# A hybrid decoder block on eight cores: token-major q, k and v, weights issued first, and an order of work written by a planner

## The chip, the cores and the metric

One Trainium2 chip, eight cores. Each core runs the same program on 2048 of the 16,384 tokens (batch 2, 8192 tokens each; four cores per sequence) and reads the 128 tokens ahead of its own, the halo. There is no exchange between cores. The metric is device microseconds of the slowest core.

## What is computed

```python
h = rms_norm(x, norm_gain)
pool_u, pool_z, q, k, v, attn_z, gate_logits = split(h @ w_in)
pooled = causal_multiscale_pool(pool_u)
pooled = einsum('bsgc,gcd->bsgd', pooled, pool_w) * pool_scale
pool_branch = (pooled * silu(pool_z)) @ w_branch_pool
q, k = apply_rope(q, cos, sin), apply_rope(k, cos, sin)
o = sliding_window_gqa_with_sinks(q, k, v, attn_sinks)
attn_branch = (o * silu(attn_z)) @ w_branch_attn
gates = sigmoid(gate_logits)
merged = gates[0] * pool_branch + gates[1] * attn_branch
out = rms_norm(x + merged @ w_out, final_gain)
```

The model width is 1024. w_in has 4352 columns: k and v 128 each, pooling input 512, q 512, attention gate z 512, pooling gate 512, merge gates g0 and g1 1024 each. There are 8 query heads of 64 on 2 key heads, a window of 128 tokens (each block of 128 queries sees its own and the previous key block), and pooling windows of 2, 4, 8 and 16 tokens over four groups of 128 channels. All weights are float32 in HBM and are cast to bf16 by the DMA that loads them.

## The kernel before

A core works on four supertiles of 512 tokens (`s` = 0 to 3), each of four tiles of 128 (`t`). Four kinds of stage are written as generators that yield between steps:

- `stage_a1` (line 539): per tile load x on SP, square and sum on ScalarE, two small POOL steps for the root, scale on ScalarE, eight transposes on TensorE (line 334), eviction with the gain on VectorE (line 337) into hT, which is channel-major. Then v per tile (line 384, tokens on partitions) and k by `fm_chunk` (line 349, channels on partitions, 512 tokens).
- `stage_a2` (line 590): four q chunks by `fm_chunk`. Rotation is done channel-major: ScalarE copies the chunk to SBUF (line 358), a float32 matmul with a permutation matrix swaps the halves (line 366), and three VectorE passes multiply and add (lines 368, 371, 373). It ends with the first pooling group.
- `stage_b` (line 610): attention and pooling. Per tile and key head: two score matmuls against the previous and the own key block (line 430), exponential (434), mask (440), eight value matmuls (450); the z gate (395), the quotient on VectorE (457 to 466), transposes back (477). Pooling per group: matmul, running sums on POOL (496, 502), the mean on VectorE (510), the group matmul (532), the gate.
- `stage_m` (line 649): eight chunks of two gate products, the two branch products (666, 671), two VectorE passes (674, 678), one POOL addition into mT (682). `stage_o` (line 688): per tile a reload of x into one of two buffers `ro`, 16 matmuls (710), residual (720), norm, scaling (693), store issued from POOL (699).

The order of every engine is the order in which the functions call `op`, fixed when the program is built. `Sched.op` derives the semaphore waits from the buffers read and written. `drive` (line 730) steps several generators in turn: first supertile 0's A stages, then its B stage with A of supertile 1, then B of `s + 1` with M of `s`, then A of `s + 2` with O of `s`, and at the end M and O of supertile 3 alone. Weights are issued from POOL (line 251) in the order k and v, pooling input, q, z, then the pooling matrices and gate after the halo tile's norm, and the rest (`weights_late`, line 282: both branch matrices, g0, g1, w_out) after supertile 0's A stages. x and the rotation tables are issued from SP (line 248).

## Time and profile before

| what | us |
|---|---|
| runs: lowest, median, highest of 3 | 498.89, 501.15, 526.73 |
| profiled execution: span on its slowest core | 498.1 |
| spans of the eight cores | 494.2 to 498.1 |
| first branch matmul (line 666) of supertile 0 | 125.2 |
| last matmul ends | 479.4 |

No time beside the span is given for the profiled execution; the lowest run is 0.8 us above the span. PE is TensorE's matmuls, PEld its weight loads (they lie beside matmuls), DVE is VectorE, ACT ScalarE, POOL GpSimd, SP the queue that issues loads. Matmuls overlap in the pipeline, so one of 512 columns has a row duration of 379 ns while eight in a row take 1.73 us in the chain. In the chain of waits each piece is what the next one waited for, followed back from the last instruction. KB and MB of a DMA are what it writes; of weights it reads twice that.

### The profile page before, as it was taken

To read this page: it belongs to the slowest core of one execution; us is meant where nothing else is said; L and a number is where in the kernel's file an instruction comes from. 1 tells how busy PE (TensorE), PEld (TensorE's weight loads), DVE (VectorE), ACT (ScalarE), POOL (GpSimd) and SP (SyncE) were. 2 spreads that over 40 slices of the span, in tenths; PEclk is the share of its full clock that TensorE was granted. 3 is DMA by queue.
4 is the path that set the end of the run, shared out by engine and by line. 5 is a ranking of instruction groups with operands and counts; after the bars stand their busy time and mean duration, and the time that the engine had idled before them with its cause. 6 is when DMAs were issued, how large, how long until landed. Compare 5 with 4: busy or idle time off the path is not lost.

```text
span 498.1 us, 7123 instructions; the slowest of 8 cores (494.2 to 498.1 us)
## 1 busy us (share of the span) xinstructions
PE 425.2 (85%) x2322; PEld 196.1 (39%) x2322; DVE 248.7 (50%) x351; ACT 176.8 (35%) x283; POOL 141.3 (28%) x202
## 2 busy tenths in 40 slices
PE   0086789879999998999999989999999877999840
PEld 0062344333444444444444444444444333444320
DVE  1041666766566626584666446654544454322233
ACT  2431555523473325323654243332433222212010
POOL 5200342511355222222345232214142511232121
PEclk9997899999999999999999999999999997999895
DMA  8999499998031000541040002420000014200042
GB/s 169 243 228 200 64 180 178 164 170 153 1 118 52 2 0 2 185 160 37 2 170 0 2 0 94 161 86 0 1 1 2 2 70 182 86 0 1 0 154 100
DMA packets 18772, 42.57 MB, mean 85 GB/s; under 512 B 1328, under 2 KB 7088, under 8 KB 18736
## 3 DMA queue, kind: packets, MB, share of 16 engines
q0 software_dynamic: 11824, 21.63, 22.1%
q1 hardware_dynamic: 6912, 20.49, 12.7%
q8 instruction: 19, 0.31, 0.3%
q14 instruction: 17, 0.14, 0.1%
HBM read 46.97 MB, written 8.39 MB: 111 GB/s over the span
## 4 chain that ended last, share of the span: by engine, by line
PE 70%; DMA 10%; DVE 7%; issue 5%; POOL 4%; ACT 2%; DVEq 0%; ACTq 0%; POOLq 0%; SPq 0%
PE ps L349 38%; DMA sb_w_in<-w_in_l 8%; PE ps L710 8%; PE ps L666 6%; PE ps L671 6%; PE ps L395 4%; PE ps L430 3%; PE ps L366 3%; PE ps L450 1%; DMA sb_ro<-x_c 1%; DMA out_c<-sb_ro 1%; DVE sb_ro L693 1%; POOL sb_mT L682 1%; PE ps L532 1%; DVE sb_qkf L371 1%
## 5 line engine op out<-in xcount | busy, mean ns | idle before, releaser
L349 PE MATMUL ps<-sb_hT,sb_w_in 128*128 128x512 bf16 (+1 forms) x968 | 220.5, 377 | 4.0 <-DMA sb_w_in<-w_in_l 4.0
L349 PEld LDWEIGHTS ps<-sb_hT,sb_w_in 128*128 128x128 bf16 x968 | 90.9, 99 | 115.6 <-issue 21.3
L682 POOL TENSOR_TENSOR sb_mT<-sb_sg 128x512 bf16<-128x512 f32 x32 | 42.6, 1330 | 140.2 <-DVE sb_sg L678 108.0
L710 PE MATMUL ps<-sb_w_out,sb_mT 128*128 128x512 bf16 x256 | 63.0, 399 | 8.9 <-POOL sb_mT L682 3.7
L674 DVE SCALAR_TENSOR_TENSOR sb_sg<-sb_sg,ps 128x512 f32<-128x512 f32 x32 | 21.9, 683 | 48.9 <-PE ps L666 48.9
L655 ACT ACTIVATE sb_sg<-ps 128x512 f32<-128x512 f32 x32 | 19.1, 596 | 73.4 <-POOL sb_mT L682 44.7
L440 DVE TENSOR_TENSOR sb_PT<-sb_PT,sb_msk 128x1024 bf16<-128x1024 bf16 x32 | 26.7, 833 | 34.4 <-ACT sb_PT L434 34.3
L301 ACT ACTIVATE sb_sg<-sb_ro 128x1024 bf16<-128x1024 f32 x16 | 16.9, 1057 | 71.6 <-DVE sb_ro L720 65.8
L710 PEld LDWEIGHTS ps<-sb_w_out,sb_mT 128*128 128x128 bf16 x256 | 25.4, 102 | 41.2 <-issue 17.7
L434 ACT ACTIVATE sb_PT<-ps 128x1024 bf16<-128x1024 f32 x32 | 32.6, 1020 | 13.2 <-PE ps L430 13.1
L303 POOL TENSOR_SCALAR sb_st<-sb_st 128x1 f32<-128x1 f32 x33 | 6.6, 199 | 103.9 <-ACT sb_sg L301 56.4
L693 DVE SCALAR_TENSOR_TENSOR sb_ro<-sb_ro,sb_st,sb_fg 128x1024 f32<-128x1024 f32 x16 | 20.5, 1283 | 28.4 <-POOL sb_st L306 27.0
L334 PE MATMUL ps<-sb_idb,sb_xs 128*128 128x128 bf16 x136 | 12.1, 245 | 26.1 <-ACT sb_xs L324 25.9
L666 PE MATMUL ps<-sb_gpT,sb_w_bp 128*128 128x512 bf16 x128 | 32.9, 379 | 0.0
L671 PE MATMUL ps<-sb_goT,sb_w_ba 128*128 128x512 bf16 x128 | 32.8, 379 | 0.0
L395 PE MATMUL ps<-sb_w_in,sb_hT 128*128 128x512 bf16 x128 | 30.4, 380 | 0.0
L337 DVE TENSOR_TENSOR sb_hT<-ps,sb_cst 128x1024 bf16<-128x1024 bf16 x17 | 20.3, 1219 | 19.5 <-PE ps L334 14.9
L720 DVE SCALAR_TENSOR_TENSOR sb_ro<-ps,sb_ro 128x1024 f32<-128x1024 f32 x16 | 19.5, 1222 | 20.1 <-PE ps L710 12.4
L660 ACT ACTIVATE sb_sg<-ps 128x512 f32<-128x512 f32 x32 | 19.1, 597 | 26.9 <-PE ps L349 20.3
L678 DVE SCALAR_TENSOR_TENSOR sb_sg<-sb_sg,ps 128x512 f32<-128x512 f32 x32 | 21.9, 684 | 3.2 <-PE ps L671 1.9
L489 ACT ACTIVATE sb_pu<-ps 128x512 f32<-128x512 f32 x16 | 9.5, 595 | 34.9 <-PE ps L349 29.1
L334 PEld LDWEIGHTS ps<-sb_idb,sb_xs 128*128 128x128 bf16 x136 | 9.6, 109 | 30.5 <-issue 29.7
(80 smaller groups left out, 460.0 us busy)
## 6 DMA issues: line engine op xcount, KB each, us to landing
sb_ro<-x_c SPq DMA_DIRECT2D x20, 512.0 KB, 3.7
out_c<-sb_ro POOLq DMA_DIRECT2D x16, 512.0 KB, 3.0
sb_xa<-x_c SPq DMA_DIRECT2D x12, 512.0 KB, 5.4
sb_w_in<-w_in_l POOLq DMA_DIRECT2D x4, 1024.0 KB, 42.4
sb_w_in<-w_in_l POOLq DMA_DIRECT2D x2, 2048.0 KB, 37.8
sb_w_out<-w_out_l POOLq DMA_DIRECT2D x1, 2048.0 KB, 55.6
sb_cs<-cosT SPq DMA_DIRECT2D x4, 256.0 KB, 4.4
sb_sn<-sinT SPq DMA_DIRECT2D x4, 256.0 KB, 4.8
```

Source lines behind the costliest of these rows:

```text
L334: op("pe", lambda e, kc=kc: e.transpose(out=tp[:, kc * 128:(kc + 1) * 128], in_=xs[xsi][:, kc * 128:(kc + 1) * 128], identity=idb[:, :]), ...
L349: op("pe", lambda e, kc=kc: e.matmul(bank(bk, n), lhsT=w_in[:, kc, c0:c0 + 128], rhs=hT[hi][:, kc, 0:n], start=(kc == 0), stop=(kc == 7)), ...
L395: op("pe", lambda e, kc=kc: e.matmul(bank(bz), lhsT=hT[hi][:, kc, t * 128:(t + 1) * 128], rhs=w_in[:, kc, C_Z:C_Z + 512], start=(kc == 0), ...
L434: op("act", lambda e: e.activation(out=PT[pti][:, :, :, :].rearrange("p a j q -> p (a j q)"), in_=S2, func=AF.Exp, scale=0.125), reads=[b_ ...
L440: op("dve", lambda e: e.tensor_tensor(out=PT[pti][:, :, :, :], in0=PT[pti][:, :, :, :], in1=mpair, op=ALU.mult), reads=[b_PT[pti], b_msk], ...
L666: op("pe", lambda e, kc=kc, bp=bp, oc=oc: e.matmul(bank(bp), lhsT=w_bp[:, kc, oc * 128:(oc + 1) * 128], rhs=gpT[hi][:, kc, :], start=(kc = ...
L671: op("pe", lambda e, kc=kc, ba=ba, oc=oc: e.matmul(bank(ba), lhsT=w_ba[:, kc, oc * 128:(oc + 1) * 128], rhs=goT[hi][:, kc, :], start=(kc = ...
L674: op("dve", lambda e, bp=bp: e.scalar_tensor_tensor(out=sg0[:, :], in0=sg0[:, :], scalar=1.0, in1=bank(bp), op0=ALU.add, op1=ALU.mult), re ...
L678: op("dve", lambda e, ba=ba: e.scalar_tensor_tensor(out=sg1[:, :], in0=sg1[:, :], scalar=1.0, in1=bank(ba), op0=ALU.add, op1=ALU.mult), re ...
L682: op("pool", lambda e, oc=oc: e.tensor_tensor(out=mT[:, oc, :], in0=sg0[:, :], in1=sg1[:, :], op=ALU.add), reads=[b_sg0, b_sg1], writes=[b ...
L693: op("dve", lambda e: e.scalar_tensor_tensor(out=ro[ri][:, :], in0=ro[ri][:, :], scalar=st[:, i:i + 1], in1=fg[:, :], op0=ALU.mult, op1=AL ...
L710: op("pe", lambda e, kc=kc, half=half, yb=yb, t=t: e.matmul(bank(yb + half), lhsT=mT[:, kc, t * 128:(t + 1) * 128], rhs=w_out[:, kc, half ...
```

## The change

The program is written anew around the same arithmetic. `Plan` holds tasks: engine, assumed duration, key, what is read and written. `Plan.order` plays them through in a model of time: whenever an engine is free it takes the ready task with the lowest key whose buffers can be had from their rings; DMAs share an assumed 300 GB/s equally among the queues that have work. Tasks are then emitted in the order of their modelled starts, so each engine's order is again fixed when the program is built; waits are derived as before.

- q, k and v are made with tokens on partitions: per tile eight matmuls of 256 columns (k and v) and eight of 512 (q) into two PSUM banks. VectorE multiplies 640 columns by the cosine, by the sine with halves swapped by the access pattern, copies v and adds; five transposes bring q and k to channel-major, ScalarE evicts them. The float32 permutation matmuls go.
- Scores: per tile and key block, the two key heads' matmuls follow one another (partitions 0 to 63, then 64 to 127); before, one head's two key blocks did.
- The w_in groups are tensors of their own, each row contiguous in HBM. All 13 weight DMAs come first on POOL, in the order kv, q, pooling input, z, pooling matrices, pooling gate, w_branch_pool, g0 first half, w_branch_attn, g1 first half, the second halves, w_out. Tables are issued from ScalarE and kept whole in SBUF.
- x and the output rows share one ring of four buffers; probabilities have three; the pooling input, rotary and gate buffers one slot each; two slots hold hT (the halo tile takes one of them while it lives). Stores are issued from SP instead of POOL.
- The halo's pooling input is 16 columns per matmul instead of 128. The scratch area of GpSimd's DMAs is set to 4096 bytes.

```diff
+NX, NPT = 4, 3
+NDS = {"sp": 24, "pool": 20, "act": 6}
+WGROUPS = (("kv", 0, 256), ("q", 768, 512), ("pu", 256, 512), ("z", 1280, 512), ("pz", 1792, 512),
+           ("g0a", 2304, 512), ("g1a", 3328, 512), ("g0b", 2816, 512), ("g1b", 3840, 512))
...
+    AFTER = {"pe": 0.25, "act": 0.12, "dve": 0.12, "pool": 0.15, "sp": 2.0}
+    RATE = 300e3
...
+        while done < len(self.tasks):
+            moved = True
+            while moved:
+                moved = False
+                for e, lst in ready.items():
+                    if busy[e] > now + 1e-9:
+                        continue
+                    for t in sorted(lst, key=lambda t: (t.key, t.n)):
+                        if place(t):
+                            lst.remove(t)
+                            t.start = now
+                            out.append(t)
+                            busy[e] = now + t.us
+                            if t.nbytes:
+                                flows[e].append([t, t.nbytes])
+                            else:
+                                events.append((now + t.us + self.AFTER[e], t.n, t))
+                            events.append((now + t.us, -1, None))
+                            moved = True
+                            break
...
+                rate = self.RATE / len(act)
...
+    nc = bass.Bass("TRN2", target_bir_lowering=False, dynamic_dma_scratch_size=4096)
...
+        R_x = ring("x", NX, [128, D], F32)
+        R_xs = ring("xs", 2, [128, D], BF16)
+        R_hT = ring("hT", 2, [128, 8, W], BF16, 4)
...
+        R_qa = ring("qa", 1, [128, 640], F32)
+        R_qb = ring("qb", 1, [128, 640], F32)
+        R_qr = ring("qr", 2, [128, 640], BF16)
+        R_qT = ring("qT", 2, [128, 4, W], BF16, 4)
+        R_PT = ring("PT", NPT, [128, 2, 4, 128], BF16)
+        R_sz = ring("sz", 1, [128, 512], F32)
...
+        R_pu = ring("pu", 1, [128, 16 + W], F32)
+        R_pp = ring("pp", 2, [128, 16 + W], F32)
+        R_po = ring("po", 2, [128, W], BF16)
+        R_sp = ring("sp", 1, [128, W], F32)
+        R_sg = ring("sg", 2, [128, W], F32)
+        R_mT = ring("mT", 1, [128, 8, W], BF16, 8)
...
+        def wload(label, key, dst, src, wr, nbytes):
+            P.add(label, "pool", 0.95, key,
+                  lambda: op("pool", lambda e: e.dma_start(out=dst, in_=src, max_dma_last_dim=8192),
+                             writes=wr.b(), dma=True), wr=[wr], nbytes=nbytes)
+        load("ld_id", -990, lambda: tl(V_c0)[:, 0:128], idr_d[:, :], [V_c0], 65536, "act")
+        load("ld_cst", -989, cst[:, :], cst_d[:, :], [V_cst], 43520, "act")
+        load("ld_cos", -988, cosb[:, :, :], cos_d[:, :, :], [V_cos], 278528, "act")
+        load("ld_sin", -987, sinb[:, :, :], sin_d[:, :, :], [V_sin], 557056, "act")
+        load("ld_msk", -986, lambda: tl(V_c1)[:, 0:512], msk_d[:, :], [V_c1], 262144, "act")
...
+        order = ["kv", "q", "pu", "z", "pw", "pz", "bp", "g0a", "ba", "g1a", "g0b", "g1b", "out"]
...
+                wload("ld_" + k, -1000 + i, wt[k][:, :, :].rearrange("p k c -> p (k c)"),
+                      w_d[k][:, :, :].rearrange("p k c -> p (k c)"), V_w[k], 128 * 8 * width[k] * 4)
...
+            load("ldx" + lb, key - 8, lambda: tl(x)[:, :], x_rows(n), [x], 524288)
...
+            P.add("kv" + lb, "pe", 0.88, key + 1,
+                  lambda: mm_group(qk, 256, 8, lhs, lambda kc: wt["kv"][:, kc, :], hv.b(t) + V_w["kv"].b(), 1),
+                  rd=[(hv, t), V_w["kv"]], wr=[(qk, 1)])
+            if not halo:
+                P.add("q" + lb, "pe", 1.73, key + 1.5,
+                      lambda: mm_group(qk, 512, 8, lhs, lambda kc: wt["q"][:, kc, :], hv.b(t) + V_w["q"].b(), 0),
+                      rd=[(hv, t), V_w["q"]], wr=[(qk, 0)])
...
+                op("dve", lambda e: e.tensor_tensor(out=tl(qa)[:, lo:640].rearrange("p (h d) -> p h d", d=32),
+                                                    in0=src.rearrange("p (h d) -> p h d", d=32),
+                                                    in1=cosb[:, n, :].unsqueeze(1).to_broadcast([128, 2 * nh, 32]),
+                                                    op=ALU.mult), reads=rb + V_cos.b(), writes=qa.b())
+                op("dve", lambda e: e.tensor_tensor(
+                    out=tl(qb)[:, lo:640].rearrange("p (h a d) -> p h a d", a=2, d=32),
+                    in0=src.rearrange("p (h a d) -> p h a d", a=2, d=32)[:, :, ::-1, :],
+                    in1=sinb[:, n, :].rearrange("p (a d) -> p a d", a=2).unsqueeze(1).to_broadcast([128, nh, 2, 32]),
+                    op=ALU.mult), reads=rb + V_sin.b(), writes=qb.b())
+                op("dve", lambda e: e.tensor_copy(out=vA[:, sl, :, 0:64],
+                                                  in_=bank(qk, 1)[:, 128:256].rearrange("p (g d) -> p g d", g=2)),
+                   reads=qk.b(1) + V_one.b(), writes=V_vA[sl].b())
...
+            def trq():
+                for c in range(c0, 5):
+                    op("pe", lambda e, c=c: e.transpose(out=bank_bf(tq)[:, c * 128:(c + 1) * 128],
+                                                        in_=tl(qr)[:, c * 128:(c + 1) * 128], identity=idb[:, :]),
+                       reads=qr.b() + V_idb.b(), writes=tq.b())
...
+            for kb in range(2):
+                sl = (n - 1 + kb) % 9
+                sc, pt = val(banks, 2), val(R_PT)
+                PT.append(pt)
+
+                def score(sc=sc, sl=sl):
+                    for g in range(2):
+                        op("pe", lambda e, g=g: e.matmul(
+                            bank(sc, g).rearrange("p (j q) -> p j q", j=4),
+                            lhsT=kT[64 * g:64 * g + 64, sl * 128:(sl + 1) * 128],
+                            rhs=tl(qv)[64 * g:64 * g + 64, :, t * 128:(t + 1) * 128], start=True, stop=True),
+                           reads=V_kT[sl].b() + qv.b(t), writes=sc.b(g))
+                P.add(f"sc{kb}" + lb, "pe", 0.45, key, score, rd=[V_kT[sl], (qv, t)], wr=[sc])
...
+            load("ldo" + lb, key - 10, lambda: tl(x)[:, :], x_c[r0:r0 + 128, :], [x], 524288)
...
+            P.add("st" + lb, "sp", 0.45, key,
+                  lambda: op("sp", lambda e: e.dma_start(out=out_c[r0:r0 + 128, :], in_=tl(x)[:, :]), reads=x.b(),
+                             writes=[bo], dma=True), rd=[x], nbytes=524288)
+        hvs = [val(R_hT) for _ in range(NS)]
+        qvs = [val(R_qT) for _ in range(NS)]
+        hh = val(R_hT)
+
+        def a_key(s, t):
+            return (-200 + 10 * t) if s == 0 else (-100 + 25 * t) if s == 1 else 100 * (s - 1) + 70 + 7.5 * t
+
+        for t in range(4):
+            a_tile(1 + t, a_key(0, t), hvs[0], t, qvs[0])
+        a_tile(0, -155, hh, 0, None)
+        halo_hist(hh, -60)
+        for s in range(NS):
+            gpv, gov, mv = val(R_gpT), val(R_goT), val(R_mT)
+            if s + 1 < NS:
+                for t in range(4):
+                    a_tile(1 + 4 * (s + 1) + t, a_key(s + 1, t), hvs[s + 1], t, qvs[s + 1])
             for t in range(4):
...
+                att_tile(s, t, 100 * s + 17.5 * t, hvs[s], qvs[s], gov)
+                pool_group(s, t, 100 * s + 17.5 * t - 4, hvs[s], gpv)
+            for oc in range(8):
+                m_chunk(s, oc, 100 * (s + 1) + 8.75 * oc, hvs[s], gpv, gov, mv)
             for t in range(4):
...
+                o_tile(s, t, 100 * (s + 1) + 70 + 7.5 * t, mv)
+
+        for t in P.order():
+            S.label = t.label
+            t.emit()
```

## Rows read from the trace of the kernel before

**Rows 1.** The page: busy us, share, instructions; granted clock in 40 slices.

```profile
PE 425.2 (85%) x2322; PEld 196.1 (39%) x2322; DVE 248.7 (50%) x351; ACT 176.8 (35%) x283; POOL 141.3 (28%) x202
...
PEclk9997899999999999999999999999999997999895
```

**Rows 2.** Stretches: from:to, length, busy us of each engine, clock, DMA share, GB/s.

```profile
0.00:43.30 43.30, 13.25 (x133) 10.11 (x134) 10.21 (x18) 14.82 (x24) 10.05 (x21) 0.97 1.01 218
43.30:125.20 81.90, 72.00 (x395) 32.20 (x395) 50.74 (x84) 35.33 (x55) 23.52 (x34) 0.96 0.90 151
...
226.00:293.50 67.50, 66.53 (x379) 29.84 (x377) 38.05 (x56) 29.75 (x46) 23.47 (x27) 1.00 0.09 32
392.50:420.00 27.50, 20.98 (x103) 9.07 (x101) 13.11 (x17) 5.93 (x10) 5.62 (x10) 0.88 0.25 93
...
461.60:498.10 36.50, 15.49 (x64) 6.57 (x64) 10.63 (x9) 4.60 (x8) 6.63 (x13) 0.76 0.24 87
```

**Rows 3.** The chain that ended last, first us: start, length, what.

```profile
4.00 39.14 DMA sb_w_in<-w_in_l
```

**Rows 4.** The chain in both late output stages.

```profile
403.94 1.29 DVE sb_ro L693
...
405.78 2.98 DMA out_c<-sb_ro
...
408.83 3.17 DMA sb_ro<-x_c
...
413.47 6.45 PE ps L710 x16
...
483.34 3.48 DMA sb_ro<-x_c
...
486.92 1.24 DVE sb_ro L720
```

**Rows 5.** Timeline of the last output stage, TensorE: start, length, instruction.

```profile
463.93 15.49 PE L710 MATMUL ps<-sb_w_out,sb_mT 128*128 128x512 bf16 x64 [2.35 <-POOL sb_mT L682]
```

**Rows 6.** The chain where it runs along TensorE: one group of matmuls each.

```profile
49.66 1.73 PE ps L349 x8
51.39 0.87 PE ps L366 x2
...
79.54 0.45 PE ps L384 x8
...
92.89 0.24 PE ps L450 x8
...
122.40 0.54 PE ps L430 x2
...
459.85 0.86 PE ps L666 x4
```

**Rows 7.** DMA queues until 43.1 us: packets, MB written, share of 16 engines.

```profile
q0 software_dynamic: 3515, 3.03, 52.3%
q1 hardware_dynamic: 2591, 6.34, 48.0%
```

**Rows 8.** Timeline of POOL: the last weight issues.

```profile
65.80 1.75 POOL L251 DMA_DIRECT2D sb_w_in<-w_in_l  x2
67.54 0.89 POOL L251 DMA_DIRECT2D sb_w_out<-w_out_l  x1
```

**Rows 9.** DMA issues (g1's columns, then w_out): KB written, us from issue to landing.

```profile
sb_w_in<-w_in_l POOLq DMA_DIRECT2D x1, 2048.0 KB, 43.7
...
sb_w_out<-w_out_l POOLq DMA_DIRECT2D x1, 2048.0 KB, 55.6
```

**Rows 10.** Groups by line and form, VectorE: busy us, mean ns, idle before.

```profile
L337 DVE TENSOR_TENSOR sb_hT<-ps,sb_cst 128x1024 bf16<-128x1024 bf16 x17 | 20.3, 1219 | 19.5 <-PE ps L334 14.9 <-PE ps L384 4.5
...
L368 DVE TENSOR_TENSOR sb_t<-ps,sb_sn 128x512 f32<-128x512 f32 x12 | 8.2, 687 | 9.0 <-PE ps L366 8.4 <-PE ps L477 0.5
```

More of the change, by code:

```diff
@@ L99, in op, with __init__, take, give @@
         return tok
-def build_program(debug_taps=()):
-    nc = bass.Bass("TRN2", target_bir_lowering=False)
+class Ring:
+    def __init__(self, name, slots, parts=1):
+        self.name = name
+        self.bufs = [[Buf(f"{name}{i}_{p}") for p in range(parts)] for i in range(slots)]
+        self.free = list(range(slots))
+        self.parts = parts
+    def take(self):
+        return self.free.pop(0) if self.free else None
+    def give(self, slot):
+        self.free.append(slot)
+class Banks:
+    def __init__(self):
+        self.buf = [Buf(f"bank{i}") for i in range(8)]
+        self.free = list(range(8))
+    def take(self, n):
+        if n == 2:
+            best = None
+            for p in range(0, 8, 2):
+                if p in self.free and p + 1 in self.free:
+                    age = max(self.free.index(p), self.free.index(p + 1))
+                    if best is None or age < best[0]:
+                        best = (age, p)
+            if best is None:
+                return None
+            self.free.remove(best[1])
+            self.free.remove(best[1] + 1)
+            return best[1]
+        best = None
+        for b in self.free:
+            rank = (b ^ 1 in self.free, self.free.index(b))
+            if best is None or rank < best[0]:
+                best = (rank, b)
+        if best is None:
+            return None
+        self.free.remove(best[1])
+        return best[1]
@@ new lines, with __init__, b @@
+class Val:
+    __slots__ = ("ring", "slot", "left", "last", "rd", "parts", "banks")
+    def __init__(self, ring, parts=1, banks=0, slot=None):
+        self.ring = ring
+        self.slot = slot
+        self.left = 0
+        self.banks = banks
+        self.parts = banks if banks else (ring.parts if ring is not None else parts)
+        self.last = [None] * self.parts
+        self.rd = [[] for _ in range(self.parts)]
+    def b(self, part=None):
+        src = self.ring.buf[self.slot:self.slot + self.banks] if self.banks else self.ring.bufs[self.slot]
+        return list(src) if part is None else [src[part]]
@@ L133, in build_program @@
     with es:
-        w_in = sb("w_in", [128, 8, IN_COLS], BF16)
+        wt = {k: sb("w_" + k, [128, 8, n], BF16) for k, _, n in WGROUPS}
         w_bp = sb("w_bp", [128, 4, D], BF16)
@@ new lines, in build_program, with fixed @@
+        R_gpT = ring("gpT", 2, [128, 4, W], BF16, 4)
+        R_pu = ring("pu", 1, [128, 16 + W], F32)
[4 more added lines that the diff above has]
+        R_mT = ring("mT", 1, [128, 8, W], BF16, 8)
+        hist = sb("hist", [128, 4, 16], F32)
+        def fixed(name, parts=1):
+            return Val(Ring(name, 1, parts), slot=0)
+        V_w = {k: fixed("w_" + k) for k, _, _ in WGROUPS}
@@ new lines, in build_program, with val @@
+        V_bp, V_ba, V_out, V_pw = (fixed(n) for n in ("bp", "ba", "out", "pw"))
+        V_cst, V_fg, V_msk, V_idb, V_esink, V_psc, V_cos, V_sin, V_one = (
+            fixed(n) for n in ("cst", "fg", "msk", "idb", "esink", "psc", "cos", "sin", "one"))
+        V_hist = [fixed(f"hist{g}") for g in range(4)]
+        V_kT = [fixed(f"kT{i}") for i in range(9)]
+        V_vA = [fixed(f"vA{i}") for i in range(9)]
+        def val(r, n=0):
+            return Val(banks, banks=n) if r is banks else Val(r)
@@ new lines, in tl, with bank, bank_bf, load @@
+        def tl(v):
+            return v.ring.sb[v.slot]
+        def bank(v, i=0, n=512):
+            o = (v.slot + i) * 512
+            return ps[:, o:o + n]
+        def bank_bf(v):
+            return ps[:, v.slot * 512:(v.slot + 1) * 512].bitcast(BF16)
+        outs = []
+        def load(label, key, dst, src, wr, nbytes, eng="sp"):
+            P.add(label, eng, 0.45, key,
+                  lambda: op(eng, lambda e: e.dma_start(out=dst() if callable(dst) else dst, in_=src),
+                             writes=[b for v in wr for b in v.b()], dma=True), wr=wr, nbytes=nbytes)
```

981 lines of the change are left out of this document (401 added, 580 removed).

## The prediction

> **What bounds the kernel now.** I read the page's busy table first, then the stretches, then the chain of waits. TensorE is busy 425.2 of 498.1 us, far above any other engine, and its granted clock falls below 0.9 only between some 37 and 62 us, near 415 us and at the end [rows 1]. The table of stretches [rows 2] says where it is really the bound. From 226 to 293.5 us it works 66.53 of 67.5 us at clock 1.00: nothing else counts there. Three stretches are different. Until 43.3 us it does 13 us of work, from there to 125.2 us VectorE works 50.74 of 81.9 us and the DMA share is 0.90, and in 392.5:420 and 461.6:498.1 TensorE works 20.98 of 27.5 and 15.49 of 36.5 us.
>
> The chain names the causes. The start is one link: the q columns of w_in, issued at 4.00 us, end 39.14 us later, and the first q matmul waits for them [rows 3]. In 392.5:420 (the output stage of supertile 2) the chain goes from scaling a tile to its store to the reload of the same buffer, and only then does TensorE go on, at 413.47 us at half pace: there are only two row buffers [rows 4]. The same loop returns at the end: the last matmul ends at 463.93 + 15.49 = 479.4 us [rows 5], but the last tile's addition waits for a reload that could begin only at 483.34 us, after the store before it, and so begins at 486.92 us [rows 4].
>
> **Part 1: matmul work.** Prices from the chain [rows 6]: eight matmuls of 512 columns 1.73 us, four 0.86, eight of 128 columns 0.45, eight of 65 columns 0.24, a rotary pair (one float32 matmul of 512 columns) 0.87, a score pair 0.54. Before, per supertile: transposes and v, 8 x 0.45 = 3.6; k and q, 5 x 1.73 = 8.7; rotary, 5 x 0.87 = 4.3; sum 16.6. Attention and pooling: 12 x 1.73 = 20.8 (z, u, pool z), 8 score pairs 4.3, 8 x 0.24 = 1.9, small ones 1.8; sum 28.8. Branches and merge: 16 x 1.73 + 16 x 0.86 = 41.4. Output: 8 x 1.73 = 13.8. Together 100.6, times 4, plus 3.4 for the halo tile: 406 us. After: the rotary matmuls go (-4.3); k and v become one product of 256 columns per tile, 4 x 0.87 = 3.5 instead of 1.73 + 1.8; five transposes per tile come, 4 x 0.28 = 1.1 (0.45/8 each). That stage is 13.3, the supertile 97.3, the total 392 us.
>
> The score matmuls are regrouped so that neighbours use key rows 0:64 and 64:128. No row of before shows that order; its pairs share their rows. Bounds: 0 (0.54 stays) to one of the two wholly hidden, 32 x 0.27 = -8.6 us. The nearest row is serial, so I take 0. The Trainium skill's page "TensorE: Matmul & The Clock Gate" (Part 3: Packing small matmuls) says that matmuls which use different row groups of the array run at the same time; by it nearly the whole -8.6 would come, and no run so far shows it.
>
> **Part 2: the start.** All 13 weight DMAs are issued first, at 0.9 us each (two in 1.75 us [rows 8]): POOL is taken until about 2 + 13 x 0.9 = 14 us and the first tile's two small POOL steps wait behind them, where before they came after four. This costs nothing as long as q lands later; without that cover it is some 5 us. Rate of the weights: w_out's 2048 KB (4.2 MB of float32 read) landed 67.54 + 55.6 - (66.7 + 43.7) = 12.7 us after the g1 columns [rows 8, 9], so 330 GB/s read alone. Until 43.1 us the POOL queue wrote 3.03 MB (6.06 MB read, since float32 becomes bf16 on the way) and SP's 6.34 MB [rows 7]: 12.4 MB in some 40 us, 310 GB/s. Now only kv and q (3.1 MB) stand up to the first q matmul, beside four x tiles (2.1) and the tables on ACT (1.2): 6.4 MB / 0.31 = 21 us, from 4 us on; with a refilled x tile or two on the way q lands at about 27 us instead of 43.1. From there VectorE is next: the same stage took it 10.21 + 50.74 = 61 us [rows 2]. Its rotary keeps three passes; a pass of 640 elements costs 0.687 x 640/512 = 0.86 us [rows 10], eight tiles 20.6 instead of ten chunks x 3 x 0.69 = 20.6, and copying v comes in from ACT (9 x 0.2). So 63 us, of which the five norm evictions (1.22 each [rows 10]) and casts, 7 us, lie before 27 us. 56 us remain: supertile 0's attention cannot end before 83 us, and at 90% density it ends at 90 us. The weights agree: up to g1's first half 18.1 MB of weights, 6.8 of x and 1.2 of tables at 0.3 MB/us is 88 us. The halo tile holds the second normalised-input slot until the pool columns land (about 40 us), so supertile 1 starts only then; supertile 0 fills TensorE until there. I take 90, bounds 83 (VectorE full) and 117 (27 + 56/0.62, VectorE at the 50.74/81.9 of before).
>
> **Part 3: the ends.** One ring of four row buffers, loads issued early, takes the reload out of both output stages. In 392.5:420 the two waits of the chain and the half-clock run (6.45 us for 3.45) go: about 8 us. At the end the last addition follows its matmul at once, and what remains is 498.1 - 486.92 = 11.2 us plus 0.2. Stores move from POOL to SP; a store that waits holds the loads behind it, between 0 and its landing of some 3.4 us [rows 4], and the other three buffers cover it.
>
> **Sum.** Before: at 125.2 us TensorE has done 75 us of its 406 (3.4 halo, 2 x 16.6, 28.8, and 9.6 of supertile 1 and of the first gates). 125.2 + 331 + 18.7 after the last matmul leaves 23.2 us of idle inside. After: at 90 us it has done 3 + 2 x 13.3 + 28.8 + 3.5 = 62, 330 remain, the inner idle is 23.2 - 8.2 = 15, the tail 11.4. 90 + 330 + 15 + 11.4 = 446.4 us, against the profiled execution's span of 498.1; the lowest run shown is 0.8 above that span and the median 3.1, so I say 447.5 us. I cost the new order at nothing in the dense middle, since TensorE hides it there (66.53 of 67.5); where that cover goes, each gap counts in full.
>
> **The rivals.**
> A, faster: score pairs overlap in the 24 pairs outside the start (-6.5) and VectorE runs full at the start (-7): 434 us. For it: nothing else sits on these engines then. Against it: the pool groups' one-slot buffers.
> B, the written order waits. Each engine's order is fixed from assumed durations and an assumed 300 GB/s shared equally; in the start, what lands late blocks what is ready behind it. VectorE then does no better than its 0.62 of before: 117 instead of 90, 474 us. For it: read rates of 310 and 330 GB/s in the rows, and no equal shares (kv, pu and q took 41 us beside SP's transfers); one-slot buffers for rotary, z and pool input.
> C, the weights come no sooner: DMAs were already at share 0.90 to 1.01 until 125.2 us [rows 2], so only the idle share there, some 8 us, and the rotary matmuls are won in the start: 125.2 - 8 - 8.6 = 109 for 90, 466 us. Against it: order alone puts q second instead of third.
> D, slower: POOL is held on its weight issues. The program gives these DMAs a smaller scratch area; if POOL must wait until earlier transfers drain, every normalisation (which needs POOL) stands behind it, and TensorE starts nothing. Each us of the first normalisation beyond about 22 us adds one. At 70 us it costs 48 (496 us), from 75 us on it is slower than now; if all but the last weights must have landed (about 100 us) it is 525 us. Against it: the last issues of before took 0.9 us each with four outstanding [rows 8]. The Trainium skill's page "DMA: Bandwidth & Descriptors" (SWDGE vs HWDGE vs iDMA) says that descriptors issued from GpSimd are kept in rings in a carve-out of SBUF, which is why a smaller area could hold it; no trace here shows a hold.
>
> **How the numbers follow.** Forecast (439 to 460 us) 0.46, A 0.20, B 0.21, C 0.05, D 0.08. The range 426 to 482 leaves out the fastest corner of A, the worst of B and D, some 0.17. A measurement can tell about 2%, 10 us. Faster takes all but D and a bad corner of B: 0.90; within 2% 0.05; slower 0.05, the late half of D.
>
> **What would show it.** Right: q's first matmul near 27 us; the first branch matmul near 90 us; no float32 matmuls; TensorE busy near 400 us; no reload in the output stages; 11 us after the last matmul. B shows as TensorE idle between 40 and 120 us behind a DMA or VectorE while other work is ready; D as POOL's DMA issues lasting many us. The forecast is wrong if the first branch matmul comes after 110 us, or if the dense middle has more than 15 us of gaps.

## The result, and the profile after

The changed kernel takes 447.0 us (median of 4 runs, 446.52 to 447.84) against 500.53 us for the kernel before on the same chip: ratio 0.8933, 95% interval 0.8902 to 0.8965. One of the four runs of the kernel before was in a slower state of the chip (526.73 us), and so was one run each of two versions below (523.9 and 477.0 us); the medians count them, the ratios and intervals do not. The forecast was 447.5 us. The sum behind it is a different matter: the start was forecast 20 us too short, and three other terms, all too long, made up for it.

The page of the changed kernel, its busy table and the granted clock in 40 slices (compare [rows 1]):

```profile
PE 395.2 (89%) x2321; PEld 193.1 (43%) x2321; DVE 238.9 (54%) x357; ACT 170.5 (38%) x278; POOL 130.8 (29%) x187
...
PEclk9999999999999999999999999999999999999998
```

Its span is 445.1 us, 53.0 less than before. TensorE is busy 30.0 us less and idle 23.0 us less. Where, the stretches tell. I cut both kernels at the first branch matmul, from which on TensorE is busy for nine tenths of the time or more. First the kernel before, then the changed kernel (columns as in [rows 2]):

```profile
0.00:125.20 125.20, 85.25 (x527) 42.31 (x527) 60.95 (x102) 50.14 (x79) 33.57 (x55) 0.96 0.94 174
125.20:498.10 372.90, 339.91 (x1796) 153.80 (x1795) 187.70 (x249) 126.62 (x205) 107.73 (x147) 0.97 0.15 56
```

```profile
0.00:110.40 110.40, 71.68 (x513) 39.79 (x514) 60.39 (x104) 50.98 (x81) 32.48 (x60) 0.98 1.00 206
110.40:445.10 334.70, 323.48 (x1809) 153.35 (x1807) 178.49 (x255) 119.49 (x197) 98.27 (x127) 0.99 0.16 55
```

The start ends 14.8 us sooner, but TensorE's idle time in it is nearly what it was: 125.20 - 85.25 = 40.0 before, 110.40 - 71.68 = 38.7 now. Behind it the idle time falls from 33.0 to 11.2 us and the work by 16.4 us. So most of the gain (38.2 of 53.0 us) lies behind the start, where I had looked for less of it.

In the dense part nothing but TensorE counts now. A whole supertile, in which it is never idle, and the last output stage:

```profile
168.30:264.00 95.70, 95.70 (x570) 46.87 (x568) 58.22 (x85) 41.65 (x68) 29.86 (x43) 1.00 0.19 67
...
421.30:445.10 23.80, 15.48 (x64) 6.56 (x64) 9.76 (x8) 4.60 (x8) 2.97 (x8) 0.86 0.22 89
```

The chain of waits of the changed kernel (start, length, what), where [rows 3] and [rows 4] stood before:

```profile
2.96 25.11 DMA sb_qb<-masks
...
28.50 1.23 DVE sb_hT L496
...
29.97 3.57 PE ps L472 x16
...
59.03 14.55 DMA sb_x<-x_c
...
75.61 2.94 PE ps L472 x8
...
123.68 0.54 PE ps L651 x4
...
219.58 0.54 PE ps L651 x4
...
421.36 15.49 PE ps L472 x64
...
437.01 1.24 DVE sb_x L753
...
440.77 1.28 DVE sb_x L759
```

The two longest links of the start are DMAs, and neither is a weight. The first is the masks table, last of five loads on ScalarE's queue. VectorE casts it before the first norm eviction in its written order, and stands 19.6 us for it:

```profile
DVE sb_msk L425 <- DMA sb_qb<-masks: 19.6, 1, 19.6
```

So the first kv product starts at 29.97 us and q's first matmul at 40.94, though q's weights had landed at 2.33 + 25.1 = 27.4 us, as forecast:

```profile
sb_w_q<-w_q POOLq DMA_DIRECT2D x1, 1024.0 KB, 25.1
```

The second is an x tile, issued at 59.03 us and there at 73.6: ScalarE stands for it in its order, with q and k evictions and TensorE's next product behind it. That product then runs mostly at the lower of the two clock levels (2.94 us for 1.73; the mean granted clock from 75.6 to 78.55 us is 0.62).

Both output stages are as forecast: no reload in the chain. The last matmul ends at 421.36 + 15.49 = 436.85 us, the last addition begins 0.16 us later, and 8.3 us after that matmul the kernel ends.

### The profile page after: what moved, and what is told of

Its sections match the earlier page's. It is cut to its first block, busy times and chain, and to the rows that moved or that the text cites. A ratio compares the mean times of both kernels' runs of the same rounds, so it can differ in the third digit from the quotient of the medians.

```text
span 445.1 us, 6903 instructions; the slowest of 8 cores (441.2 to 445.1 us)
## 1 busy us (share of the span) xinstructions
PE 395.2 (89%) x2321; PEld 193.1 (43%) x2321; DVE 238.9 (54%) x357; ACT 170.5 (38%) x278; POOL 130.8 (29%) x187
## 3 DMA queue, kind: packets, MB, share of 16 engines
q0 software_dynamic: 3536, 13.24, 17.9%
## 4 chain that ended last, share of the span: by engine, by line
PE 80%; DMA 9%; DVE 4%; issue 2%; POOL 2%; ACT 2%; ACTq 0%; POOLq 0%; DVEq 0%; SPq 0%
PE ps L472 73%; DMA sb_qb<-masks 6%; DMA sb_x<-x_c 3%; PE ps L677 2%; PE ps L651 2%; PE ps L491 1%; DVE sb_hT L496 1%; PE ps L704 1%; PE ps L541 1%; POOL sb_pp L594 1%; PE ps L615 1%; POOL sb_mT L737 1%; DVE sb_sg L733 0%; ACTq L404 0%; DVE sb_qr L533 0%
## 5 line engine op out<-in xcount | busy, mean ns | idle before, releaser
L733 DVE SCALAR_TENSOR_TENSOR sb_sg<-sb_sg,ps 128x512 f32<-128x512 f32 x64 | 43.4, 684 | 47.9 <-PE ps L472 43.1
L472 PE MATMUL ps<-sb_w_kv,sb_hT 128*128 128x256 bf16 x136 | 19.9, 297 | 18.4 <-DVE sb_hT L496 17.6
L753 DVE SCALAR_TENSOR_TENSOR sb_x<-ps,sb_x 128x1024 f32<-128x1024 f32 x16 | 19.6, 1222 | 30.6 <-PE ps L472 30.6
L472 PE MATMUL ps<-sb_w_z,sb_hT 128*128 128x512 bf16 x128 | 31.3, 389 | 2.4 <-ACT sb_kT L551 2.4
L472 PE MATMUL ps<-sb_hT,sb_w_pu 128*128 128x512 bf16 (+1 forms) x160 | 31.2, 337 | 0.5 <-DVE sb_gpT L618 0.5
L594 POOL TENSOR_TENSOR sb_pp<-sb_pp 128x525 f32<-128x525 f32 (+2 forms) x24 | 30.2, 1260 | 3.6 <-POOL sb_pp L594 0.4
L456 ACT ACTIVATE sb_xs<-sb_x 128x1024 bf16<-128x1024 f32 x17 | 17.9, 1056 | 34.4 <-DMA sb_x<-x_c 16.3
L472 PE MATMUL ps<-sb_hT,sb_w_pz 128*128 128x512 bf16 x128 | 30.2, 379 | 0.8 <-ACT sb_PT L658 0.8
L472 PE MATMUL ps<-sb_hT,sb_w_g1b 128*128 128x512 bf16 x128 | 30.3, 380 | 0.0
L472 PE MATMUL ps<-sb_hT,sb_w_g1a 128*128 128x512 bf16 x128 | 30.3, 379 | 0.0
L472 PE MATMUL ps<-sb_hT,sb_w_g0b 128*128 128x512 bf16 x128 | 30.2, 379 | 0.0
L472 PE MATMUL ps<-sb_hT,sb_w_g0a 128*128 128x512 bf16 x128 | 30.2, 379 | 0.0
## 6 DMA issues: line engine op xcount, KB each, us to landing
sb_w_q<-w_q POOLq DMA_DIRECT2D x1, 1024.0 KB, 25.1
```

The costliest lines, as they stand in the source:

```text
L456: lambda: op("act", lambda e: e.activation(out=junk[1](), in_=tl(src)[:, :], func=AF.Square, accum_out=tl(v)[:, 0:1]), reads=src.b(), writ ...
L472: op("pe", lambda e, kc=kc: e.matmul(bank(v, i, n), lhsT=lhs(kc), rhs=rhs(kc), start=(kc == 0), stop=(kc == k8 - 1)), reads=rb, writes=v.b(i))
L594: lambda cur=cur, nxt=nxt, sh=sh, lo2=lo2: op("pool", lambda e: e.tensor_tensor(out=tl(nxt)[:, lo2:N], in0=tl(cur)[:, lo2:N], in1=tl(cur)[ ...
L733: lambda bb=bb, g=g: op("dve", lambda e: e.scalar_tensor_tensor(out=tl(g)[:, :], in0=tl(g)[:, :], scalar=1.0, in1=bank(bb), op0=ALU.add, o ...
L753: lambda: op("dve", lambda e: e.scalar_tensor_tensor(out=tl(x)[:, :], in0=ps[:, yb.slot * 512:(yb.slot + 2) * 512], scalar=0.5, in1=tl(x)[ ...
```

## The experiments

In this table "norm" is the start of the first norm eviction on VectorE, T is the start of the first branch product and "rest" is the time from there to the end of the span, all in us on the slowest core of the profiled execution; the ratio is to the kernel before, with its interval. The versions were measured on several chips, each beside the kernel before, so ratios compare better than medians.

| kernel | median us | ratio | norm | T | rest |
|---|---|---|---|---|---|
| the change | 447.0 | 0.8933 (0.8902, 0.8965) | 28.5 | 110.4 | 334.7 |
| masks first | 445.9 | 0.8873 (0.8833, 0.8913) | 17.4 | 109.2 | 334.7 |
| scores by head | 450.8 | 0.8951 (0.8893, 0.9009) | 31.5 | 114.3 | 333.8 |
| scores by head, apart | 458.8 | 0.9154 (0.9115, 0.9192) | 29.3 | 114.2 | 342.5 |
| kv twice, late tiles | 455.9 | 0.9069 (0.9021, 0.9117) | 28.6 | 113.5 | 342.1 |
| weights in 16 KB pieces | 476.9 | 0.9481 (0.9434, 0.9528) | 36.5 | 142.4 | 334.0 |
| weights in 4 KB pieces | 473.0 | 0.9442 (0.9413, 0.9472) | 59.1 | 136.9 | 334.9 |
| mixed pieces | 443.5 | 0.8845 (0.8815, 0.8875) | 23.8 | 106.7 | 334.9 |
| mixed pieces, masks first | 440.9 | 0.8804 (0.8765, 0.8843) | 22.2 | 102.9 | 335.1 |
| the same, w_out later | 442.8 | 0.8825 (0.8787, 0.8862) | 16.3 | 106.5 | 334.9 |

The rest is 333.8 to 335.1 us in every kernel whose work behind T is unchanged, while T goes from 102.9 to 142.4: whatever is late in the start costs its full length, and nothing of it is caught up later. T itself varies: "kv twice" has the change's own order and data until T and shows 113.5, and on the eight cores of the change's own profiled execution T is 107.6 to 110.7. So a difference of 3 us in one core's T decides nothing, and where it matters the range over the eight cores is given.

**Is TensorE the bound behind T?** k and v products of the last eight tiles issued twice:

```diff
-  lambda: mm_group(qk, 256, 8, lhs, ...)
+  lambda: [mm_group(qk, 256, 8, lhs, ...) for _ in range(2 if n >= 9 else 1)]
```

> Edit: the k and v product of the eight tiles from the ninth on is issued twice into the same bank (8 more matmuls of 256 columns each, 0.87 us a tile, 7.0 us of TensorE in all); order and result stay. Theory 1 (behind the first branch product TensorE alone sets the time): 7.0 us slower, 454 us, with the gaps behind 110 us as before. Theory 2 (other engines or tile rings still set the pace there and TensorE has slack): 0 to 2 us slower.

Measured: the rest grows by 7.4 us for 7.0 us of added work. Theory 1 holds; TensorE has no slack where the work was added.

**Do the score products overlap?** First the grouping alone, scores by head again:

```diff
-  for kb in range(2):      # sc{kb}: heads 0 and 1
+  for g in range(2):       # sc{g}: key blocks 0 and 1
```

> Edit: scores are again issued by head (both key blocks of one head, the same 64 rows, one after the other) instead of by key block (the two heads, the two halves of the rows, one after the other); number and shapes of the instructions are the same, the list scheduler moves a few of them in the first 110 us. Theory 1 (two products on the two halves of the rows run side by side, 0.27 us a pair against 0.54): 32 pairs saved, of which those behind the start count: 6.5 to 8.6 us slower, 453.5 to 455.6 us, with score rows of 0.54 us a pair again. Theory 2 (they run one after the other, and the short rows of the chain are records that are missing): within 1 us of 447.

The rest did not grow (333.8), and the four scores of a tile still take 0.54 us:

```profile
127.74 0.54 PE ps L651 x4
```

That fits neither theory as I had put them: the scheduler had left the four next to each other, two heads among them. So the second head's pair was moved behind the next TensorE task:

```diff
+  if seq[b].label[:2] != "sc" and b < pos[f"ex1 {n}"]:
+      seq.insert(b, seq.pop(a))        # a: sc1 of a tile, b: behind the next PE task
```

> Edit: scores by head as in the run before, and the second head's two scores are issued one TensorE task later, so that something that uses all 128 rows stands between the two heads. In the unpaired run the four scores of a tile still stood next to each other and still took 0.54 us, and the first branch product to the end of the span was 333.8 us against 334.7 in the changed kernel. Theory 1 (the two halves of the rows run side by side whenever their products are neighbours in the queue, whatever the order among them; apart they cost 0.54 us for two): some 12 tiles behind the first branch product pay 0.54 us more, so that this stretch becomes 340 to 342 us, and the time goes up by 6 to 8 us for it. Theory 2 (the half-height products are as fast alone as side by side): the stretch stays within 1 us of 334.

The chain of that run shows each pair with its own 0.54 us, as in the kernel before [rows 6]:

```profile
127.39 0.54 PE ps L651 x2
127.92 1.83 PE ps L472 x8
129.75 0.54 PE ps L651 x2
...
228.36 0.54 PE ps L651 x2
```

The rest is 342.5 us, 7.8 more than in the change, half a us above the 340 to 342 of theory 1 (on the eight cores 340.8 to 342.5, and 333.2 to 334.9 in the change). The median is 11.8 us longer; the other 4 us are T, about as much as T varies by. So two products on the two halves of the rows run side by side when they are neighbours. Of the two orders among the neighbours that were run, neither is better; a product on all 128 rows between the heads takes the gain away. The Trainium skill's page "TensorE: Matmul & The Clock Gate" (Part 3: Packing small matmuls — row/col tiling) says that row groups work at the same time, and these runs agree.

**Is it the masks?** One key moved, so that the masks load goes ahead of the rotary tables on ScalarE's queue:

```diff
-  load("ld_msk", -986, ...)
+  load("ld_msk", -988.5, ...)
```

> Edit: the masks load goes ahead of the two rotary tables on ScalarE's queue, nothing else moves. Theory 1 (the written VectorE order is held by one late table: in the changed kernel's trace the mask cast waits 19.6 us for a load that lands at 28.07 us, and the first norm evictions stand behind it): the cast comes near 12 to 15 us, the first q/k/v product near 16 instead of 29.97, q's first matmul at about q's landing (27 to 28 us, was 40.94), and the kernel is 8 to 12 us faster, 435 to 439 us. Theory 2 (the start is set by what the DMA engines bring, weights and x tiles, and TensorE only waits elsewhere): the wait goes, but the first branch matmul stays within 3 us of 110.4 and the time within 3 us of 447.

The wait shrank as theory 1 says, and the time did as theory 2 says:

```profile
DVE sb_msk L425 <- DMA sb_qb<-masks: 5.2, 1, 5.2
```

T is 109.2 us (108.0 to 110.3 on the eight cores, 107.6 to 110.7 in the change), and the interval overlaps that of the change. TensorE was busy for 8.51 us by 28.5 us, where it had been for 1.94. But x tiles hold it now, and between 41 and 60 us it has gaps and a mean granted clock of 0.64, where the change had 1.00 (columns as before):

```profile
41.00:60.00 19.00, 13.21 (x108) 8.10 (x109) 11.03 (x22) 12.37 (x21) 4.05 (x10) 0.64 1.03 224
```

The chain has two x tiles, the second being the same hold as in the change:

```profile
20.99 23.48 DMA sb_x<-x_c
...
56.21 16.16 DMA sb_x<-x_c
```

The longest wait of the list was cover for the next, not a price.

**Why are x tiles late?** The weights stream in pieces of 8 KB of a row; the x tiles share the DMA engines with them. Only the piece size was changed:

```diff
-  e.dma_start(out=dst, in_=src, max_dma_last_dim=8192)
+  e.dma_start(out=dst, in_=src, max_dma_last_dim=16384)
```

> Edit: the weight loads are cut into pieces of 16 KB of a DRAM row instead of 8 KB; order and bytes stay. Theory 1 (a queue's share of the DMA engines goes by the size of its pieces, and the weights' large pieces squeeze the x tiles): the x tile loads issued between 13 and 25 us take 25 to 30 us instead of 19 to 23, ScalarE's wait for the x tile that lands at 73.6 grows, and the kernel is 3 to 8 us slower. Theory 2 (the share does not go by the piece): x loads and time as they were, within 1 us of 447.

Theory 1 has the direction; but the kernel is 30 us longer, where I expected 3 to 8. The chain of that run:

```profile
14.31 29.59 DMA sb_x<-x_h
...
47.62 24.22 DMA sb_x<-x_c
...
76.64 28.04 DMA sb_x<-x_c
```

and the time from issue to landing of the x tiles issued between 12 and 27 us, minimum, median and maximum, in the change and then in this run:

```profile
DMA to landing us min/median/max: 19.1/21.7/23.0
```

```profile
DMA to landing us min/median/max: 29.6/31.0/35.3
```

Three x loads in a row now stand in the chain, and T is 142.4. The weights themselves land hardly sooner (q's load takes 22.8 us instead of 25.1). The Trainium skill's page "DMA: Bandwidth & Descriptors" (Queues, rings and completion order) says that a DMA engine takes turns between its queues, a packet of descriptors at a time. If a turn moves more bytes when the pieces are larger, that rule gives their queue a larger share, and the two answers above agree with that. The other way round, 4 KB:

> Edit: the opposite of the run with 16 KB pieces: all weight loads in pieces of 4 KB, twice as many descriptors. Two effects are told apart by the trace. If a queue's share of the DMA engines goes by the size of its pieces, the x tile loads issued between 13 and 25 us take 12 to 16 us (19 to 23 with 8 KB, more with 16 KB). If the smaller descriptor scratch holds GpSimd while it issues (rival D of the prediction), GpSimd sits on a late weight issue for tens of us, its first rstd comes near 60 us instead of 10.91, and the time is 35 to 45 us longer, 480 to 490 us. If it does not hold it, the kernel is 5 to 10 us faster than the changed kernel, 437 to 442 us.

The hold of GpSimd came; the other effect can be read only later. GpSimd's timeline (start, length, instruction, in brackets the idle time before):

```profile
6.75 0.79 POOL L409 DMA_DIRECT2D sb_w_g0a<-w_g0a  x1
18.93 0.76 POOL L409 DMA_DIRECT2D sb_w_ba<-w_ba_l  x1 [11.39 <-issue]
...
54.48 0.89 POOL L409 DMA_DIRECT2D sb_w_out<-w_out_l  x1 [12.81 <-issue]
55.44 0.19 POOL L461 TENSOR_SCALAR sb_st<-sb_st 128x1 f32<-128x1 f32 x1
```

Eight weight loads go out at once, the ninth waits 11.39 us, and the first small step of a normalisation comes at 55.44 us. This is rival D, with the first normalisation step at 55 us. The change itself is clear of it: its thirteen issues took 0.60 to 0.85 us each and ended at 10.72 us. What tells held from not held in these runs is the number of pieces, not of loads or of bytes. GpSimd's queue in the change (no hold), in the mixed version further below (the thirteenth load waits) and here (the ninth does): packets, MB written, share:

```profile
q0 software_dynamic: 3536, 13.24, 17.9%
```

```profile
q0 software_dynamic: 4176, 13.24, 18.8%
```

```profile
q0 software_dynamic: 6736, 13.24, 18.3%
```

No x tile was issued between 13 and 25 us in this run, so the 12 to 16 us that I gave for them cannot be seen here. T moved by 26.5 us and the median by 26, not the 35 to 45 that I gave: the x tiles issued from 50 us on landed in 8 to 11 us (10 to 15 in the change), and TensorE lost less from there. The Trainium skill's page "DMA: Bandwidth & Descriptors" (SWDGE vs HWDGE vs iDMA), cited in the prediction, puts the rings for GpSimd's descriptors into SBUF. The holds fit rings that are full, but no run changed the size of that area, so that part is not shown.

**A version with both holds loosened.** Masks first, 4 KB for the four weights of first use, 16 KB for w_out, 8 KB for the others:

```diff
+  max_dma_last_dim={"ld_out": 16384}.get(label, 4096 if label[3:] in ("kv", "q", "pu", "z") else 8192)
```

> Edit: masks first on ScalarE's queue, as in the run before, and the weights of the first use (kv, q, pu, z) in pieces of 4 KB, w_out, which is needed last, in 16 KB, the others in 8 KB as they were. Theory 1 (x tiles are squeezed by the size of the weights' pieces, and with the masks out of the way the late x tiles are the last hold on the first branch product): the x tile that lands at 72 to 73 us lands near 60, the first branch product comes 6 to 10 us sooner than 110, 435 to 441 us. Theory 2 (the bytes behind the weights set the first branch product; x share only moves waits about): within 3 us of 446.

Theory 1 holds for the time and for T: 102.9 (101.6 to 102.9 on the eight cores), and 440.9 us; its interval lies wholly below that of the change. The x tiles issued between 12 and 27 us take half as long:

```profile
DMA to landing us min/median/max: 9.3/10.7/11.9
```

The hold at 60 to 70 us is shorter but not gone: one x tile still lands at 66.6, where theory 1 had it near 60. The mixed pieces without the masks:

> Edit: mixed pieces of the weights alone, with the masks last on ScalarE's queue as in the changed kernel. Masks first alone moved the first branch product by 1 us (109.2), masks first and mixed pieces together by 7.5 us (102.9). Theory 1 (two holds in a row: the mask cast that lands late, and the x tile that lands late; taking one away shows the other): 3 to 5 us slower than the run with both, 444 to 446 us. Theory 2 (only the x tiles' share of the DMA engines counts): the same as with both, 440 to 442 us.

443.5 us lies between the two theories: 3.5 us better than the change and 2.6 worse than with both, but the two intervals overlap. T speaks for theory 1: it is 103.5 to 106.7 us on the eight cores, and no core of the version with both is above 102.9. So the masks are worth some 2 us once the x tiles come sooner (medians of the cores 104.8 and 102.7), in one execution of each. And one thing more was in sight in the version with both: w_out's issue held GpSimd for 7.5 us ahead of the first small step of a normalisation (rstd, the reciprocal root):

```profile
17.80 0.73 POOL L409 DMA_DIRECT2D sb_w_out<-w_out_l  x1 [7.51 <-issue]
```

> Edit: the kernel with the masks first and mixed pieces, and w_out's load issued after the reciprocal root of the fourth x tile instead of right behind the other weights, where it held GpSimd for 7.5 us ahead of the first rstd; order on the other engines as there. Theory 1 (the first rstd is on the path of the start): the first norm eviction comes near 16 us instead of 22, the first branch product 3 to 6 us sooner than 102.9, 435 to 438 us. Theory 2 (the x tile that ScalarE waits for until 66.6 us, and the weights' own landings, set the first branch product): within 1.5 us of 440.9.

The first eviction did come at 16.3 us, but 442.8 us is no gain: 1.9 us more than the version with both, with intervals that overlap, a little beyond what theory 2 allowed. The halo tile and the x tiles behind it are now asked for from 15.0 us on (20.9 there), while q is under way. q's load takes 30.5 us (26.2 there) and becomes the hold:

```profile
2.49 30.51 DMA sb_w_q<-w_q
```

T is 106.5. Until T the DMA share is 1.02 here and 1.01 there, so what one load gains another gives, which is theory 2's reason; and with the new gaps the mean granted clock until T is 0.92 (0.98 there).

**How much of the start is DMA at all?** The run with 4 KB pieces answers this, slow as it is. Once its GpSimd is free, at 55.4 us, its chain of waits has no DMA link up to T. Still the stretch from its first norm eviction to T takes 77.8 us. That run, and below it the same stretch of the change (columns as in [rows 2]):

```profile
59.10:136.90 77.80, 68.87 (x505) 38.18 (x503) 58.52 (x100) 45.32 (x73) 22.64 (x39) 0.98 0.75 154
```

```profile
28.50:110.40 81.90, 69.73 (x497) 38.24 (x498) 58.47 (x101) 40.63 (x67) 20.18 (x35) 0.98 1.03 202
```

TensorE is busy for 68.87 of the 77.8 us, VectorE for 58.52. On the eight cores the stretch takes 75.4 to 77.9 us there and 79.9 to 82.2 in the change. So in the change the waits for x tiles cost some 4 us of it, and the masks a late beginning. The table's "norm" and T say the same of the other versions: masks first begins at 17.4 and needs 91.8, w_out later begins at 16.3 and needs 90.2. The best one begins at 22.2 and needs 80.7, only 2.9 above the run without a DMA link. The masks and the x tiles hide each other: with neither, a beginning at 17.4 and 77.8 us more would put T near 95 us (an estimate from the two runs, which no run shows).

**Parts of the change alone, on the kernel before.** All weights first, in the change's order of use:

```diff
-  wcols(["pu"], ...); wcols(["q"], ...); wcols(["z"], ...)
+  wcols(["q"], ...); wcols(["pu"], ...); wcols(["z"], ...); weights_mid(); weights_late()
```

> Edit: the kernel before with this one part of the change: all weight loads are issued at the start on GpSimd's queue, in the order kv, q, pu, z, pw, pz, bp, ba, g0, g1, out, and the last gain vector behind them; all else is the kernel before. Theory 1 (the start was bound by late weights, as the prediction's first step has it): the weights land some 10 us sooner or more, the first stages close up, 8 to 15 us faster than before, 486 to 493 us. Theory 2 (the weights alone give nothing, since the hand-written order of the start and the DMA engines' total stay as they were): within 3 us of before; the gain of the change's start then comes from the new order.

It is slower by 9 us: 509.87 us, ratio 1.0181 (1.0151 to 1.0212). Neither theory had that. The written order of TensorE wants pu first, which now lands third; by 43.3 us TensorE has done 7.53 us of work (13.25 in [rows 2]):

```profile
0.00:43.30 43.30, 7.53 (x58) 6.05 (x58) 7.55 (x11) 13.10 (x19) 14.07 (x26) 1.00 1.00 216
```

The same with pu ahead of q, as the kernel before has it:

> Edit: the kernel before with all weight loads first, as in the run that was 9 us slower, but with pu ahead of q as the hand-written order of the kernel before has it. Theory 1 (that run lost time because pu, which the written order of TensorE wants first, landed third, behind q): within 3 us of before, and the first 43 us hold some 13 us of TensorE work again (7.5 in that run, 13.25 in the kernel before). Theory 2 (the late weights, issued early, take DMA time from the x tiles whatever the order): again 5 to 10 us slower. Theory 3 (the prediction's step: earlier weights are worth time by themselves): 5 us or more faster than before.

500.74 us, ratio 0.9989 (0.9965 to 1.0013), theory 1:

```profile
0.00:43.30 43.30, 13.22 (x132) 10.04 (x132) 10.56 (x18) 14.82 (x24) 14.10 (x26) 0.98 0.99 217
```

So in the kernel before, issuing the weights first is worth nothing by itself, and their new order costs time as long as the instructions that use them keep theirs. Four row buffers instead of two in the last output stages:

```diff
-  ri = cnt["ro"] % 2
+  ri = cnt["ro"] % (2 if s < 2 else 4)      # ro0, ro1, xa0, xa1
```

> Edit: the kernel before with four row buffers in its last output stages instead of two (the two that hold x in the front stages are free by then); all else is the kernel before. Theory 1 (the prediction's term for the tile rings: TensorE waits there for residual rows that wait for the store of the row before): 15.4 us faster, 485 to 488 us. Theory 2 (the stages are bound by GpSimd's queue, which issues the stores in order behind other work, and not by the buffers): 0 to 5 us faster.

495.67 us, ratio 0.9907 (0.9872 to 0.9942): a third of theory 1's 15.4, and at the end of theory 2's 0 to 5. The stores and reloads are gone from the chain, as meant, but in the last stage the additions still come 4.95 us apart:

```profile
475.18 1.23 DVE sb_ro L721
...
480.13 1.23 DVE sb_xa L721
...
485.09 1.23 DVE sb_xa L721
...
488.84 1.29 DVE sb_xa L694
```

VectorE's written order puts a tile's scaling (L694) ahead of the next tile's addition (L721), and the scaling waits for the square sum on ScalarE and the root on GpSimd. GpSimd's stores, theory 2's reason, are not in this chain until the last one. In the changed kernel that wait is gone from the chain too: its last output stage is one piece of 15.49 us on TensorE.

## Why the prediction was right, and where it was not

**The start: the step that failed.** "56 us remain: supertile 0's attention cannot end before 83 us, and at 90% density it ends at 90 us." T was 110.4 (107.6 to 110.7 on the eight cores). VectorE's amount was right: 63 us forecast up to there, 60.39 measured, and 58.47 of them from the first norm eviction on. The beginning came close by luck: 27 was meant for q's landing, and 28.5 is the masks' doing. The density was not right: 58.47 us in the 81.9 us from 28.5 to T is 0.71, nearer to the 0.62 of before, my far bound, than to 0.90. VectorE was the wrong engine to count. "From there VectorE is next" passes over TensorE, for which the same prediction has 62 us of work until T: between 27 and 90 us it would have had to be busy nearly all the time. With no DMA link in the chain the stretch takes 77.8 us, 68.87 of them TensorE's. So of the 20.4 us some 15 are this (77.8 for 90 - 27 = 63), some 4 are x tiles (81.9 for 77.8), to which I had given "a refilled x tile or two on the way" as bytes but no latency, and 1.5 are the beginning. What holds TensorE in the other 9 of the 77.8 us was not taken apart. The weights did not do it, as forecast: g1's first half landed at 89.0 (88 forecast). By my own mark (first branch matmul after 110 us) the forecast's reasons are wrong here, if by 0.4 us on the slowest core.

**"This costs nothing as long as q lands later".** The weight issues on POOL cost nothing, right. But the norm evictions and casts that I laid before 27 us beside it stood behind the masks; the cover was there and not used. By the run with the masks first this alone cost some 1 us by the medians, 3 by the ratios and nothing that T on the eight cores shows, since the x tiles were the next hold.

**Matmul work.** Forecast 330 us behind T, measured 323.5. Some 4 of these 6.5 us only lie on the other side of the cut: at the prediction's own prices the matmuls that ran before the later T come to 66 us, not 62 (counted by shape in the trace, an estimate). The score pairs, taken at 0 within bounds of 0 to -8.6, are worth 5.9 behind T at 0.27 for each of the 22 pairs there, and their separation cost 7.8: the far bound was right, and the Trainium skill's rule on row groups, cited in the prediction, against the nearest row. Some 3 us come back as work that ran slower than its price, 1.7 of them in the last output stage (15.49 us for 8 x 1.73). A supertile takes 219.58 - 123.68 = 95.9 us with the pairs side by side and 228.36 - 129.75 = 98.6 with them apart; 97.3 was forecast without overlap.

**Inner idle.** "The inner idle is 23.2 - 8.2 = 15" was mis-sized. Measured: 334.7 - 323.5 - 8.3 = 2.9 us. The 23.2 were not all idle to begin with: in the kernel before TensorE was idle for 372.9 - 339.9 - 18.7 = 14.3 us there, and the other 8.9 were matmuls that took longer than their prices (339.9 us for 331), at a mean granted clock of 0.97 (0.99 in the change). I carried both over into the new order, which has little of either. It was worth more than its row buffers: buffers alone gave 5 us in the kernel before.

**The tail.** 11.4 forecast, 8.3 measured. From the last addition to the last scaling it is as before (3.76 us). The old end that I had copied has a DRAIN of GpSimd of 2.27 us behind its last store; in the change GpSimd issues no store and its DRAIN, from 440.0 us on, is over before the last scaling ends. The rest of the 3.1 us is a shorter issue and landing from SP. (The 3.4 us that the prediction gives for a store's landing is not in [rows 4], which show 2.98; its term was taken at nothing.)

Together: 446.4 + 20.4 - 6.5 - 12.1 - 3.1 = 445.1, the span. The right total is two errors of one size: a start priced 20.4 us too short, and 21.7 us too much for what lies behind it. Some 4 us of both are the same matmuls on either side of the cut; that the others cancel is luck. Rival A's first half (pairs) came. B (the written order waits on what lands late) shows in the chain as TensorE idle behind an x tile, but that cost some 4 us of its 27. C put T at 109, 1.4 us from what was measured, for a reason that did not hold: q's weights landed at 27.4 us instead of 43.1. D came only where the pieces were smaller.

## What to carry to other kernels

Cut a profile where the densest engine becomes full, and price what lies before and behind that point apart: here the rest was 334 to 335 us whatever the start did. Add up every engine's work for the start too, not only that of the engine that seems next: TensorE's 69 us were the larger amount here, not VectorE's 58. In a start that the DMA engines fill, the latency of the small loads counts beside the bytes of the large ones; here it went with the piece size of the bulk stream, and smaller pieces helped until their issuing engine was held. A part of a change can give nothing alone or even cost (weights first), and a wait that heads the list can be cover for the next: undo one before believing either.

## What the runs showed of the hardware that I had not expected

The piece size of the weight loads sets how long other loads beside them take: x tiles of 512 KB took 29.6 to 35.3 us with 16 KB pieces, 19.1 to 23.0 with 8 KB, and 11.6 to 13.8 with 4 KB where they were issued at like times (the version with w_out later; 9.3 to 11.9 in the one issued from 20.9 us on). GpSimd was held on weight loads of the same 13.24 MB when they were cut into 4176 or 6736 packets, not at 3536. Half-height products are paired by nearness, not by order: four in a row took 0.54 us whether heads alternated or not, and two apart from the others took the same 0.54.
